# GpSimd takes the key-number sums of the product-key search, one head behind VectorE

## The chip, the cores and the metric

The kernel runs on one core of a Trainium2 chip. The metric is device time in microseconds (us) of one launch; the runs before the change gave a median of 5031.31 us.

## What is computed

One layer of a streaming encoder is run for 512 prompt frames and 32 frames of a second request group, 544 tokens in all: a DeltaNet branch beside an attention branch, a cross-attention into a memory, and then a mixer with 128x128 single-neuron experts, of which every token takes sixteen for each of eight heads. Only the mixer matters here:

```python
def peer_block(xb, w_q, sub_keys, u_tab, v_tab):
    n = xb.shape[0]
    q = (xb @ w_q).reshape(n, PEER_HEADS, 2, PEER_HALF)
    s = jnp.einsum('nhpc,hpkc->nhpk', q, sub_keys.astype(q.dtype)).astype(jnp.float32)
    v1, i1 = lax.top_k(s[:, :, 0], PEER_TOPK)
    v2, i2 = lax.top_k(s[:, :, 1], PEER_TOPK)
    cand = (v1[..., :, None] + v2[..., None, :]).reshape(n, PEER_HEADS, PEER_TOPK * PEER_TOPK)
    cidx = (i1[..., :, None] * PEER_N_KEYS + i2[..., None, :]).reshape(n, PEER_HEADS, PEER_TOPK * PEER_TOPK)
    best, sel = lax.top_k(cand, PEER_TOPK)
    eidx = jnp.take_along_axis(cidx, sel, axis=-1)
    gate = jax.nn.softmax(best, axis=-1)
    u = jnp.take(u_tab, eidx, axis=0)
    hid = jax.nn.gelu(jnp.einsum('nd,nhkd->nhk', xb, u.astype(xb.dtype)).astype(jnp.float32))
    coef = (gate * hid).astype(xb.dtype)
    return jnp.einsum('nhk,nhkd->nd', coef, jnp.take(v_tab, eidx, axis=0).astype(xb.dtype))
```

## The kernel before, in words

TensorE multiplies every weight tile in three products of rounded halves (high by high, high by low, low by high). ScalarE makes the high half of a 128x2048 tile (`round_e`, L1616) and VectorE the low half (`split_e`, L2169); TensorE may start on tile n once `split_e(n)` is done.

For the mixer most tokens are not gathered: 384 of them are multiplied with all 128 rows of experts (`row_tile`, L1250, 48 matmuls over 384 columns each), and 160 slots, 128 of the last tokens and 32 folded ones, are picked from memory row by row with indirect DMAs (`take_u`, L804, on GpSimd; `tail_dot`, L2334, on VectorE).

The place around the change is the search for the sixteen best pairs of keys. On TensorE, `queries_and_rows` runs eight times, once for each head i. It does, twice over (j = 0 and 1): a query tile (`query_tile`, L1241, 96 matmuls over 272 columns), a row tile, and then the scores of that half against the 128 keys (`scores`, L1261, 10 matmuls). In tile numbers, head i has the query tiles 4i and 4i+2 and the row tiles 4i+1 and 4i+3; the row tiles are rows 2i and 2i+1. Rows 16 to 23 follow alone as tiles 32 to 39.

VectorE runs a loop over the heads (seven passes and a copy written out for head 7), in which splits and the search alternate:

- `top_keys(i, 1)` waits for the scores of the head's second half and finds their sixteen best keys (first instruction a COPY, L2221); then `split_e(4i+5)`
- `candidates(i)` converts the key numbers to floats in `tif`, adds all 16x16 pairs into `cand` and begins their sorting; then `split_e(4i+6)`
- `best_of` finishes the sorting and writes for each winner which of sixteen first keys and which of sixteen second keys it has (`abf`)
- `top_keys(i, 2)` does the first half of the next head; then `split_e(4i+7)`
- `keys_of(0)`: an is_equal against 0..15 (L2273), a multiply by the key numbers (L2277) and a sum over sixteen (L2279), all over 128x1280; then `split_e(4i+8)`, and `keys_of(1)`

The results stand in `slots`. ScalarE, after each row tile, applies Gelu into one of two `hid` buffers (`row_out`, L1706) and rounds the next tile. GpSimd sends each row of `hid` to memory (`save_hid`, L785); `row_out(r)` waits for the landing of row r-2 (`hid_out`). After row 19 ScalarE takes the exponentials of `best` (L1731), VectorE makes the softmax, the gather numbers and the semaphore `idx`, and only then does `split_e(37)` for row 21. GpSimd waits for `idx` before the first pick.

Of the kernel before, what the change touches and what calls it, by code (L numbers as in the profile page):

```python
# [14 lines left out]
ACT = mybir.ActivationFunctionType  # L15
ALU = mybir.AluOpType
AX = mybir.AxisListType

P = 128
# [6 lines left out]
HEADS = 8  # L26
# [11 lines left out]
TOPK = 16  # L38
QT = 5
# [65 lines left out]
ROW_P = ROW_C - 3  # L105
# [20 lines left out]
def program(nc, t):  # L126
    with ExitStack() as ctx:
        def sem(name):
            return ctx.enter_context(nc.semaphore(name))
# [33 lines left out]
        ident, ones, iota = cst("ident"), cst("ones"), cst("iota")  # L163
# [25 lines left out]
        consts_in, x_in, mem_in = sem("consts_in"), sem("x_in"), sem("mem_in")  # L189
# [10 lines left out]
        def upto(count, reg=None, per=0):  # L200

            return count if reg is None else reg * per + count
# [132 lines left out]
        s = {n: sem("gdn_" + n) for n in names}  # L335
# [131 lines left out]
        def hi_slot(n, reg=None):  # L467
# [7 lines left out]
        hid_t, e = view(arena, e, 1, PICKS)  # L475
        coef_t, e = view(arena, e, 1, PICKS)
        gate_t, hid_t, coef_t = gate_t[:, 0, :], hid_t[:, 0, :], coef_t[:, 0, :]
        assert e <= KD * NT
        qps, e = view(arena, BIG, 2, NT)
        cand, e = view(arena, e, QT, TOPK * TOPK)  # L480
# [12 lines left out]
        assert e <= BIG + OAB_N, e  # L493
        tv4, tif4 = (v.rearrange("p q (s n) -> p q s n", s=2) for v in (tv, tif))
        abf, slots = abf.rearrange("p a (q n) -> p a q n", q=QT), slots.rearrange("p (j q) n -> p j q n", j=3)
        zs = zs[:, 0, :]
        tiu = ctx.enter_context(nc.sbuf_tensor("tiu", [P, QT, 2 * TOPK], U32))
        selu = ctx.enter_context(nc.sbuf_tensor("selu", [P, 3, QT, TOPK], U32))
        eidx = ctx.enter_context(nc.sbuf_tensor("eidx", [P, P], U32))
        pk = {n: sem("peer_" + n) for n in  # L500
              "keys_in qs s sev top gexp sl slT slTe eq g gev gfree hTp hTe idx x_in".split()}

        x_idx = selu[0:NS].rearrange("p a q n -> p (a q n)")[:, 0:P]
        eidx_x = tiu[:, 0, 0:EXTRA]
# [41 lines left out]
        q_free, hid_free, hid_ready = sem("q_free"), sem("hid_free"), sem("hid_ready")  # L546
        hid_out, g_out = [sem("hid_out0"), sem("hid_out1")], [sem("g_out0"), sem("g_out1")]
        u_picked, v_picked = [sem(f"u_picked{b}") for b in range(2)], [sem(f"v_picked{b}") for b in range(4)]
        dotted, hid_act, tail_sum, tail_T = sem("dotted"), sem("hid_act"), sem("tail_sum"), sem("tail_T")
        hidv_in, gatv_in = [sem(f"hidv_in{b}") for b in range(2)], [sem(f"gatv_in{b}") for b in range(2)]  # L550
        c_ready, c_rounded, c_split = sem("c_ready"), sem("c_rounded"), sem("c_split")
        y_full, y_free, y_out = sem("y_full"), sem("y_free"), sem("y_out")
# [126 lines left out]
        def _(pool):  # L679
# [101 lines left out]
            def save_hid(r, reg=None, per=0):  # L781
                dst = t["hid"][r] if reg is None else \
                    t["hid"][bass.ds(reg * per + r, 1)].rearrange("o p n -> p (o n)")
                pool.wait_ge(hid_ready, upto(r + 1, reg, per))
                pool.dma_start(dst, hid[:, r % 2, :]).then_inc(hid_out[r % 2], 16)  # L785

            with pool.Fori(0, (ROW_P - 1) // 2) as i:
                for q in range(2):
                    save_hid(q, i, 2)
            pool.wait_ge(pk["idx"], 1)  # L790
            for n in range(4):
                rows_n, cols_n = slice(EXTRA * n, EXTRA * (n + 1)), slice(EXTRA * n, EXTRA * (n + 1))
# [37 lines left out]
        def _(pe):  # L830
# [445 lines left out]
            for r in range(ROW_B, ROW_C):  # L1276
                row_tile(r + 16, r)
                if r == ROW_C - 3:
                    pe.wait_ge(pk["sl"], 1)
                    for j in range(3):  # L1280
                        for q in range(3):
                            mm = nc.tensor.transpose(psum[:, 4 + j, q * P:(q + 1) * P], slots[:, j, q, :], ident)
                    mm.then_inc(pk["slT"], 1)
                if r == ROW_C - 2:
                    pe.wait_ge(pk["slTe"], 1)
                    pe.wait_ge(h_made, 5)
                    for k in range(KD):
                        mm = nc.tensor.matmul(psum[:, 4 + k // 4, (k % 4) * P:(k % 4 + 1) * P],
                                              hx[:, k, :], ident, start=True, stop=True)
                    mm.then_inc(pk["hTp"], 1)  # L1290
# [76 lines left out]
        def _(act):  # L1367
# [358 lines left out]
            for r in range(ROW_B, ROW_C):  # L1726
                row_out(r + 16, r)
                round_e(r + 18)
                if r == ROW_C - 5:
                    act.wait_ge(pk["top"], 1)  # L1730
                    nc.scalar.activation(best, best, ACT.Exp).then_inc(pk["gexp"], 1)  # L1731
                if r == ROW_C - 3:
                    act.wait_ge(pk["slT"], 1)
                    nc.scalar.activation(slotT, psum[:, 4:7, 0:ND], ACT.Copy)
                    act.drain().then_inc(pk["slTe"], 1)
                if r == ROW_C - 2:
                    act.wait_ge(pk["hTp"], 5)
                    nc.scalar.activation(htok_x, psum[:, 4:8, :].rearrange("p b (k n) -> p (b k) n", k=4), ACT.Copy)\
                        .then_inc(pk["hTe"], 1)
# [21 lines left out]
            for r in range(ROW_C, NKEY):  # L1761
                row_out(r + 16, r)
                round_e(r + 18)
                if r in (NKEY - 5, NKEY - 2):
                    round_c((r - (NKEY - 5)) // 3)
                if r < ROW_D:
                    for g in range(2):
                        gate_out(2 * (r - ROW_C) + g)
                if r == ROW_DOTS:
                    act.wait_ge(dotted, PICKS)  # L1770
                    nc.scalar.activation(hid_t, hid_t, ACT.Gelu_apprx_tanh).then_inc(hid_act, 1)
            def dense_square(n):
                act.wait_ge(x_tile, 2 * KD + n + 1)
                if n >= 3:
# [33 lines left out]
        def _(dve):  # L1808
# [358 lines left out]
            def split_e(n, reg=None, per=0):  # L2167
                dve.wait_ge(w_rounded, upto(W_BEFORE + n + 1, reg, per))
                nc.vector.tensor_tensor(e_lo[n % R], e_raw[n % R], as_f32(hi_slot(n, reg)), ALU.subtract)\  # L2169
                    .then_inc(w_split, 1)  # L2170
# [96 lines left out]
                nc.vector.tensor_copy(abf, selu[:, 1:3])  # L2267
                dve.drain()

            def keys_of(a, cols):  # L2270
                four = [P, QT, TOPK, TOPK]
                eq4 = eqb.rearrange("p (q k) j -> p q k j", q=QT)
                nc.vector.tensor_tensor(eq4, abf[:, a].unsqueeze(3).to_broadcast(four),  # L2273
                                        iota[:, 0:TOPK].unsqueeze(1).unsqueeze(1).to_broadcast(four),
                                        ALU.is_equal)
                dve.drain()
                nc.vector.tensor_tensor(eq4, eq4, tif4[:, :, a, :].unsqueeze(2).to_broadcast(four), ALU.mult)  # L2277
                dve.drain()
                nc.vector.tensor_reduce(slots[:, a, :, cols], eq4, AX.X, ALU.add)  # L2279
                dve.drain()  # L2280

            top_keys(0, 0)
            split_e(3)
# [1 line left out]
            with dve.Fori(0, HEADS - 1) as i:  # L2285
                cols = bass.ds(i * TOPK, TOPK)
                top_keys(i, 1)
                split_e(5, i, 4)
                candidates(i)
                split_e(6, i, 4)  # L2290
                best_of(cols)
                top_keys(i, 2)
                split_e(7, i, 4)
                keys_of(0, cols)
                split_e(8, i, 4)
                keys_of(1, cols)
            cols = slice((HEADS - 1) * TOPK, HEADS * TOPK)
            top_keys(HEADS - 1, 1)
            split_e(33)
            candidates(HEADS - 1)  # L2300
            split_e(34)
            best_of(cols)
            split_e(35)
            for a in range(2):
                keys_of(a, cols)
            dve.sem_inc(pk["top"], 1)
            split_e(36)

            dve.wait_ge(pk["gexp"], 1)
            nc.vector.tensor_reduce(zs, best.rearrange("p q (h k) -> p (q h) k", k=TOPK), AX.X, ALU.add)  # L2310
            dve.drain()
            nc.vector.reciprocal(zs, zs)
# [1 line left out]
            nc.vector.tensor_tensor(slots[:, 2].rearrange("p q (h k) -> p (q h) k", k=TOPK),  # L2314
                                    best.rearrange("p q (h k) -> p (q h) k", k=TOPK),
                                    zs.unsqueeze(2).to_broadcast([P, QT * HEADS, TOPK]), ALU.mult)
            dve.drain().then_inc(pk["sl"], 1)
            nc.vector.scalar_tensor_tensor(out=hid_t[:, 0:TAIL], in0=slots[:, 0, Q_TAIL, :], scalar=float(NKEY),
                                           in1=slots[:, 1, Q_TAIL, :], op0=ALU.mult, op1=ALU.add)
# [60 lines left out]
            for r in range(ROW_C, NKEY):  # L2380
                if r < ROW_D:
                    for g in range(2):
                        one_hots(2 * (r - ROW_C) + g)
                split_e(r + 17)
                if r in (NKEY - 4, NKEY - 1):
                    split_c((r - (NKEY - 4)) // 3)
                for k in tail_slots(r):
                    if k == TAIL:
                        dve.wait_ge(pk["hTe"], 5)
                    tail_dot(k)  # L2390
                if r == ROW_DOTS:
                    dve.wait_ge(hid_act, 1)
                    dve.wait_ge(pk["x_in"], 16 * 8)
                    nc.vector.tensor_tensor(coef_t, hid_t, gate_t, ALU.mult)
                    dve.drain()
                    coefficients(0)
                if r == NKEY - 3:
                    coefficients(1)
# [227 lines left out]
```

## Time and profile before

| | us |
|---|---|
| median of 3 runs | 5031.31 (5028.31 to 5032.72) |
| the profiled execution, its time | 5025.87 |
| its span | 5024.3 |
| TensorE busy | 4917.6 (98%) |
| VectorE busy | 3129.6 (62%) |
| ScalarE busy | 1600.2 (32%) |
| GpSimd busy | 706.1 (14%) |
| mean granted clock of TensorE | 0.993 |

Times in the rows below are counted from the start of the span. A matmul's busy time includes its pipeline, so consecutive matmuls overlap and a busy share of 98% is no statement on how well the engine is used; what is read here is where it stood idle and for whom. The search fills 2513 to 2863 us of the span.

### The profile page before, as it was taken

The numbers are of one execution on the slowest core, as the hardware profiler recorded it, in microseconds if no ns is written. First come the engines' busy times: TensorE is split into PE (matmuls) and PEld (weight loads), VectorE is DVE, ScalarE is ACT, GpSimd is POOL, SyncE is SP. The second block draws the span as 40 slices with busy tenths as digits, with TensorE's granted clock in tenths as the row PEclk, the third lists the DMA queues.
The fourth block names the chain that finished last, engine by engine and source line by source line (L and its number), as shares of the span: only waits on it lengthen the run. The fifth ranks groups of instructions, "written<-read, shape, count | busy, mean of one in ns | idle before, by whom it ended". The sixth has DMA issues, their size and how long they took to land.

```text
span 5024.3 us, 83155 instructions
## 1 busy us (share of the span) xinstructions
PE 4917.6 (98%) x35827; PEld 4767.0 (95%) x35827; DVE 3129.6 (62%) x3935; ACT 1600.2 (32%) x1769; POOL 706.1 (14%) x606
## 2 busy tenths in 40 slices
PE   8999999999999999999899999999999999999998
PEld 7999999999999999989899999999999999999998
DVE  6555544444555343223489989987666677777777
ACT  4444323323444222122222234443222222222222
POOL 0000000000000000000000033333332222222221
PEclk9999999999999999999999999999999999999999
DMA  6422232223333432231322378988888899989995
GB/s 250 161 99 105 98 100 83 83 81 126 107 117 128 140 112 85 85 108 68 120 102 101 112 296 340 340 336 332 339 325 306 327 339 328 329 328 335 333 329 206
DMA packets 263067, 1010.01 MB, mean 201 GB/s; under 512 B 47760, under 2 KB 127760, under 8 KB 176784
## 3 DMA queue, kind: packets, MB, share of 16 engines
q1 hardware_dynamic: 177840, 547.93, 31.0%
q0 software_dynamic: 68832, 442.58, 23.3%
q10 hardware_dynamic: 16128, 15.60, 0.9%
q8 instruction: 207, 3.39, 0.3%
q14 instruction: 60, 0.49, 0.0%
HBM read 918.77 MB, written 87.24 MB: 200 GB/s over the span
## 4 chain that ended last, share of the span: by engine, by line
PE 76%; DVE 13%; DMA 6%; issue 2%; DVEq 2%; ACT 1%; POOL 1%; ACTq 0%; SPq 0%; PEldq 0%; POOLq 0%
PE psum L1328 20%; PE psum L941 13%; PE psum L1138 12%; PE psum L1250 10%; PE psum L912 7%; PE psum L1155 4%; DMA arena<-in_u,eidx 3%; DVE e_lo L2169 3%; DMA tmp<-in_u,eidx 1%; PE psum L889 1%; DVE arena L2334 1%; DVE tmp L2334 1%; DVE tmp L2363 1%; PE psum L873 1%; DVE tmp L2358 1%
## 5 line engine op out<-in xcount | busy, mean ns | idle before, releaser
L2169 DVE TENSOR_TENSOR e_lo<-ring,e_hi 128x2048 fp32r<-128x2048 f32 x270 | 618.9, 2292 | 319.7 <-ACT e_hi L1616 305.8
L1616 ACT ACTIVATE e_hi<-ring 128x2048 fp32r<-128x2048 f32 x270 | 517.7, 1918 | 799.4 <-PE psum L1328 650.3
L1250 PE MATMUL psum<-h_hi,e_hi 128*128 128x384 f32 x2032 | 696.0, 343 | 24.7 <-DVE e_lo L2169 24.6
L1328 PE MATMUL psum<-c_hi,e_hi 128*128 128x384 f32 x2048 | 685.6, 335 | 7.4 <-issue 3.7
L1250 PE MATMUL psum<-h_hi,e_lo 128*128 128x384 f32 x2048 | 689.5, 337 | 0.0
L1250 PE MATMUL psum<-h_lo,e_hi 128*128 128x384 f32 x2032 | 686.0, 338 | 0.0
L1328 PE MATMUL psum<-c_lo,e_hi 128*128 128x384 f32 x2048 | 684.3, 334 | 0.0
L1328 PE MATMUL psum<-c_hi,e_lo 128*128 128x384 f32 x2048 | 684.3, 334 | 0.0
L941 PE MATMUL psum<-p_hi,e_lo 128*128 128x272 f32 x1792 | 518.1, 289 | 0.0
L1250 PEld LDWEIGHTS psum<-h_hi,e_hi 128*128 128x128 f32 x2032 | 382.9, 188 | 29.8 <-DVE e_lo L2169 15.9
L1328 PEld LDWEIGHTS psum<-c_hi,e_hi 128*128 128x128 f32 x2048 | 384.4, 188 | 12.6 <-issue 9.4
L1250 PEld LDWEIGHTS psum<-h_hi,e_lo 128*128 128x128 f32 x2048 | 385.4, 188 | 0.0
L1328 PEld LDWEIGHTS psum<-c_hi,e_lo 128*128 128x128 f32 x2048 | 384.5, 188 | 0.0
L1328 PEld LDWEIGHTS psum<-c_lo,e_hi 128*128 128x128 f32 x2048 | 384.5, 188 | 0.0
L1250 PEld LDWEIGHTS psum<-h_lo,e_hi 128*128 128x128 f32 x2032 | 382.9, 188 | 0.0
L2408 DVE SCALAR_TENSOR_TENSOR arena<-arena 128x2048 f32<-128x2048 f32 x158 | 370.8, 2347 | 4.8 <-issue 0.5
L941 PEld LDWEIGHTS psum<-p_hi,e_lo 128*128 128x128 f32 x1792 | 339.2, 189 | 0.0
L824 POOL DMA_INDIRECT arena<-in_v,eidx x128 | 232.8, 1819 | 608.1 <-DVEq L2410 596.6
L1706 ACT ACTIVATE tmp<-psum 128x384 f32<-128x384 f32 x128 | 62.8, 490 | 763.4 <-PE psum L1250 755.5
L1823 DVE TENSOR_TENSOR e_lo<-ring,w_hi 128x2048 fp32r<-128x2048 f32 x92 | 210.6, 2289 | 138.1 <-ACT w_hi L1378 136.1
L941 PE MATMUL psum<-p_hi,f_hi 128*128 128x272 f32 x896 | 276.5, 309 | 0.7 <-ACT arena L1477 0.7
L941 PE MATMUL psum<-p_hi,w_hi 128*128 128x272 f32 x896 | 269.2, 300 | 0.0
(476 smaller groups left out, 10326.4 us busy)
## 6 DMA issues: line engine op xcount, KB each, us to landing
ring<-in_weights SPq DMA_DIRECT2D x200, 1024.0 KB, 4.9
ring<-in_uT SPq DMA_DIRECT2D x128, 1024.0 KB, 6.6
ring<-in_v SPq DMA_DIRECT2D x128, 1024.0 KB, 8.7
hid<-tmp POOLq DMA_DIRECT2D x128, 192.0 KB, 6.7
gates<-arena POOLq DMA_DIRECT2D x12, 2048.0 KB, 12.9
arena<-hid SPq DMA_DIRECT2D x32, 768.0 KB, 10.4
arena<-gates SPq DMA_DIRECT2D x32, 768.0 KB, 14.8
gate_in<-tmp ACTq DMA_DIRECT2D x64, 136.0 KB, 4.6
```

The costliest lines, as they stand in the source:

```text
L824: pool.indirect_dma_start(pick_v[n % 4], None, experts, bass.IndirectOffsetOnAxis(index_of((n + TAIL) % PICKS), 0))\
L912: mm = nc.tensor.matmul(acc[j % 2][:, b, :], a, x[:, k, b * HN:(b + 1) * HN], start=(k == 0 and n == 0), stop=(k == KD - 1 and n == 2))
L941: mm = nc.tensor.matmul(psum[:, b, 0:HN], a, x[:, k, tok], start=(k == 0 and n == 0), stop=(k == KD - 1 and n == 2))
L1138: mm = nc.tensor.matmul(acc[j % 2][:, b, :], w, x[:, k, b * HN:(b + 1) * HN], start=(k == 0 and n == 0), stop=(k == KD - 1 and n == 2))
L1155: mm = nc.tensor.matmul(dst[:, b, :], a, x[:, k, b * HN:(b + 1) * HN], start=(k == 0 and n == 0), stop=(k == HEADS - 1 and n == 2))
L1250: mm = nc.tensor.matmul(psum[:, 2 + r % 2, 0:ND], w, h[:, c, 0:ND], start=(c == 0 and i == 0), stop=(c == KD - 1 and i == 2))
L1328: mm = nc.tensor.matmul(psum[:, d, 0:ND], w, c[p // 2][:, 2 * (p % 2) + r, :], start=(first and r == 0 and j == 0), stop=(last and r == 1 ...
L1616: nc.scalar.activation(hi_slot(n, reg), e_raw[n % R], ACT.Copy).then_inc(w_rounded, 1)
L1823: nc.vector.tensor_tensor(e_lo[slot], ring[:, slot, :], as_f32(hi_of(n)), ALU.subtract)\
L2169: nc.vector.tensor_tensor(e_lo[n % R], e_raw[n % R], as_f32(hi_slot(n, reg)), ALU.subtract)\
L2334: nc.vector.scalar_tensor_tensor(out=row, in0=row, scalar=1.0, in1=token, op0=ALU.mult, op1=ALU.mult, accum_out=hid_t[:, k:k + 1])\
L2408: nc.vector.scalar_tensor_tensor(out=total, in0=pick_v[n % 4], scalar=coef_t[:, k:k + 1], in1=total, op0=ALU.mult, op1=ALU.add)
```

## The change

The is_equal of both halves stays on VectorE, in a new function `matches`, which stands right behind `best_of`. The multiply and the sum over sixteen go to GpSimd, where the sum is four adds of halves (8, 4, 2, 1). For that the second half has a buffer of its own: it uses `cand`, which is free at that point. GpSimd works on head i-1 between the saves of rows 2i and 2i+1. Two semaphores tie the engines: `abf` (matches of a head are done) and `keyed` (a head's key numbers are in `slots`; VectorE waits for it ahead of `candidates`, which overwrites `tif` and `cand`). For head 7 GpSimd does its part between the saves of rows 16 and 17. Three semaphores are merged into others.

```diff
+        equal = [eqb.rearrange("p (q k) j -> p q k j", q=QT), cand.rearrange("p q (k j) -> p q k j", k=TOPK)]
...
-            with pool.Fori(0, (ROW_P - 1) // 2) as i:
-                for q in range(2):
-                    save_hid(q, i, 2)
+            four = [P, QT, TOPK, TOPK]
+
+            def keys_of(cols, head, reg=None):
+                pool.wait_ge(pk["abf"], upto(head + 1, reg, 1))
+                for a, eq4 in enumerate(equal):
+                    nc.gpsimd.tensor_tensor(eq4, eq4, tif4[:, :, a, :].unsqueeze(2).to_broadcast(four), ALU.mult)
+                    for n in (8, 4, 2):
+                        pool.drain()
+                        nc.gpsimd.tensor_tensor(eq4[:, :, :, 0:n], eq4[:, :, :, 0:n], eq4[:, :, :, n:2 * n], ALU.add)
+                    pool.drain()
+                    nc.gpsimd.tensor_tensor(slots[:, a, :, cols].unsqueeze(3), eq4[:, :, :, 0:1], eq4[:, :, :, 1:2],
+                                            ALU.add)
+                pool.drain().then_inc(pk["keyed"], 1)
+
+            pool.sem_inc(pk["keyed"], 1)
+            for r in range(2):
+                save_hid(r)
+            with pool.Fori(1, HEADS) as i:
+                save_hid(0, i, 2)
+                keys_of(bass.ds(i * TOPK - TOPK, TOPK), -1, i)
+                save_hid(1, i, 2)
+            save_hid(2 * HEADS)
+            keys_of(slice((HEADS - 1) * TOPK, HEADS * TOPK), HEADS - 1)
+            for r in range(2 * HEADS + 1, ROW_P - 1):
+                save_hid(r)
...
-                    act.wait_ge(pk["top"], 1)
-                    nc.scalar.activation(best, best, ACT.Exp).then_inc(pk["gexp"], 1)
+                    act.wait_ge(pk["sl"], 1)
+                    nc.scalar.activation(best, best, ACT.Exp).then_inc(pk["tact"], 1)
...
-            def keys_of(a, cols):
+            def matches():
                 four = [P, QT, TOPK, TOPK]
-                eq4 = eqb.rearrange("p (q k) j -> p q k j", q=QT)
-                nc.vector.tensor_tensor(eq4, abf[:, a].unsqueeze(3).to_broadcast(four),
-                                        iota[:, 0:TOPK].unsqueeze(1).unsqueeze(1).to_broadcast(four),
-                                        ALU.is_equal)
-                dve.drain()
-                nc.vector.tensor_tensor(eq4, eq4, tif4[:, :, a, :].unsqueeze(2).to_broadcast(four), ALU.mult)
-                dve.drain()
-                nc.vector.tensor_reduce(slots[:, a, :, cols], eq4, AX.X, ALU.add)
-                dve.drain()
+                for a, eq4 in enumerate(equal):
+                    nc.vector.tensor_tensor(eq4, abf[:, a].unsqueeze(3).to_broadcast(four),
+                                            iota[:, 0:TOPK].unsqueeze(1).unsqueeze(1).to_broadcast(four),
+                                            ALU.is_equal)
+                dve.drain().then_inc(pk["abf"], 1)
...
                 split_e(5, i, 4)
+                dve.wait_ge(pk["keyed"], i + 1)
                 candidates(i)
                 split_e(6, i, 4)
                 best_of(cols)
+                matches()
                 top_keys(i, 2)
                 split_e(7, i, 4)
-                keys_of(0, cols)
                 split_e(8, i, 4)
-                keys_of(1, cols)
...
             split_e(34)
             best_of(cols)
+            matches()
             split_e(35)
-            for a in range(2):
-                keys_of(a, cols)
-            dve.sem_inc(pk["top"], 1)
+            dve.sem_inc(pk["sl"], 1)
             split_e(36)
 
-            dve.wait_ge(pk["gexp"], 1)
+            dve.wait_ge(pk["tact"], 1)
...
+            dve.wait_ge(pk["keyed"], HEADS + 1)
             dve.drain().then_inc(pk["sl"], 1)
```

The code order moves instructions on VectorE. The place is the second half of a pass of its loop, from the last step of `best_of` (a CAST) to the loop's branch. Before, with `top_keys(i, 2)` cut to its first and last rows:

```order
L2267 CAST arena<-selu 128x160
L2221 COPY arena<-psum 32x128 [waits peer_s]
...
L2235 MAX_INDEX tiu<-arena 32x8
L2169 TENSOR_TENSOR e_lo_58<-ring,e_hi_72 128x2048 [waits w_rounded]
L2273 TENSOR_TENSOR arena<-arena,const 128x1280
L2277 TENSOR_TENSOR arena<-arena 128x1280
L2279 TENSOR_REDUCE arena<-arena 128x5x16
L2169 TENSOR_TENSOR e_lo_55<-ring,e_hi_71 128x2048 [waits w_rounded]
...
L2285 COMPARE_AND_BRANCH
```

The same place now:

```order
L2290 CAST arena<-selu 128x160
L2296 TENSOR_TENSOR arena<-arena,const 128x1280 x2
L2244 COPY arena<-psum 32x128 [waits peer_s]
...
L2258 MAX_INDEX tiu<-arena 32x8
L2192 TENSOR_TENSOR e_lo_58<-ring,e_hi_72 128x2048 [waits w_rounded]
...
L2192 TENSOR_TENSOR e_lo_55<-ring,e_hi_71 128x2048 [waits w_rounded]
...
L2304 COMPARE_AND_BRANCH
```

The two compares (L2273 before, L2296 now) stood behind the first of the two splits and now stand ahead of it, and ahead of `top_keys(i, 2)`; the multiplies and the reductions are gone.

GpSimd, behind its loop, from the save of row 16 on, now:

```order
L786 DMA hid<-tmp 128x384 [waits hid_ready]
L793 TENSOR_TENSOR arena<-arena 128x1280 [waits peer_abf]
L796 TENSOR_TENSOR arena<-arena 128x80x8
L796 TENSOR_TENSOR arena<-arena 128x80x4
L796 TENSOR_TENSOR arena<-arena 128x80x2
L798 TENSOR_TENSOR arena<-arena 128x5x16
...
L786 DMA hid<-tmp 128x384 [waits hid_ready] x3
L816 DMA tiu<-selu 32x32 [waits peer_idx]
```

Before, the saves of rows 17 to 19 followed that of row 16 with nothing between; now ten arithmetic instructions stand there (the five shown, twice).

## Rows read from the trace of the kernel before

**Rows 1.** The page: busy time, share of the span and instructions of each engine

```profile
PE 4917.6 (98%) x35827; PEld 4767.0 (95%) x35827; DVE 3129.6 (62%) x3935; ACT 1600.2 (32%) x1769; POOL 706.1 (14%) x606
```

**Rows 2.** Waits of TensorE, 2500 to 2880 us: us in total, times, longest

```profile
PE psum L1250 <- DVE e_lo L2169: 11.8, 7, 2.6
```

**Rows 3.** Busy by stretch, passes of VectorE's loop: length, PE, PEld, DVE, ACT, POOL, clock, DMA

```profile
2536.70:2582.36 45.66, 45.66 (x324) 45.02 (x325) 42.78 (x140) 11.24 (x9) 1.63 (x3) 1.00 0.32 113
2582.36:2628.02 45.66, 44.35 (x313) 43.49 (x313) 42.83 (x140) 9.90 (x8) 1.08 (x2) 1.00 0.30 105
```

**Rows 4.** Timeline of VectorE: start, us, line, operation, idle before and for whom

```profile
2536.69 0.28 DVE L2221 COPY arena<-psum 32x128 f32<-32x128 f32 x1 [4.63 <-PE psum L1261]
2543.72 2.29 DVE L2169 TENSOR_TENSOR e_lo<-ring,e_hi 128x2048 fp32r<-128x2048 f32 x1 [0.16 <-issue]
2553.70 2.29 DVE L2169 TENSOR_TENSOR e_lo<-ring,e_hi 128x2048 fp32r<-128x2048 f32 x1 [0.16 <-issue]
2560.77 0.28 DVE L2221 COPY arena<-psum 32x128 f32<-32x128 f32 x1
2567.78 2.29 DVE L2169 TENSOR_TENSOR e_lo<-ring,e_hi 128x2048 fp32r<-128x2048 f32 x1
2569.99 1.48 DVE L2273 TENSOR_TENSOR arena<-arena,const 128x1280 f32<-128x1280 f32 x1
2571.55 1.49 DVE L2277 TENSOR_TENSOR arena<-arena 128x1280 f32<-128x1280 f32 x1
2573.22 1.49 DVE L2279 TENSOR_REDUCE arena<-arena 128x1280 f32 x1 [0.17 <-issue]
...
2613.44 2.29 DVE L2169 TENSOR_TENSOR e_lo<-ring,e_hi 128x2048 fp32r<-128x2048 f32 x1
```

**Rows 5.** Timeline of ScalarE: L1706 after a row tile, L1699 after a query tile

```profile
2535.46 0.49 ACT L1706 ACTIVATE tmp<-psum 128x384 f32<-128x384 f32 x1 [5.72 <-PE psum L1250]
2557.33 0.49 ACT L1706 ACTIVATE tmp<-psum 128x384 f32<-128x384 f32 x1 [5.63 <-PE psum L1250]
2570.78 0.63 ACT L1699 ACTIVATE arena<-psum 128x544 f32<-128x544 f32 x1 [10.87 <-PE psum L1241]
...
2624.52 0.49 ACT L1706 ACTIVATE tmp<-psum 128x384 f32<-128x384 f32 x1 [7.25 <-PE psum L1250]
...
2852.46 0.49 ACT L1706 ACTIVATE tmp<-psum 128x384 f32<-128x384 f32 x1 [7.49 <-PE psum L1250]
...
2875.10 0.49 ACT L1706 ACTIVATE tmp<-psum 128x384 f32<-128x384 f32 x1 [10.21 <-PE psum L1250]
...
2892.02 0.49 ACT L1706 ACTIVATE tmp<-psum 128x384 f32<-128x384 f32 x1 [5.85 <-PE psum L1250]
```

**Rows 6.** Chain that ended last, 2520 to 3950 us: start, us, what (three pieces)

```profile
2862.51 2.30 DVE e_lo L2169
...
3470.24 2.21 DVE e_lo L2169
...
3472.58 438.47 PE psum L1250 x2496
```

**Rows 7.** Timeline of TensorE at three idle stretches, with what ended them

```profile
1616.45 0.52 PE L1155 MATMUL psum<-ob_hi,w_hi 128*128 128x272 f32 x2 [2.27 <-DVE ob_lo L2082]
...
2615.78 0.44 PE L1250 MATMUL psum<-h_hi,e_hi 128*128 128x384 f32 x1 [1.31 <-DVE e_lo L2169]
...
2864.86 0.69 PE L1250 MATMUL psum<-h_hi,e_hi 128*128 128x384 f32 x1 [2.58 <-DVE e_lo L2169]
```

**Rows 8.** Busy by stretch behind two of them; the clock is the third number from the end

```profile
1616.00:1619.50 3.50, 3.05 (x24) 3.06 (x25) 3.50 (x7) 2.77 (x4) 2.00 (x3) 1.00 0.55 164
...
2864.86:2868.27 3.41, 3.41 (x11) 3.41 (x12) 3.34 (x8) 0.03 (x1) 0.00 (x0) 0.51 0.63 255
```

**Rows 9.** Groups of GpSimd by form: busy us, mean ns, idle before

```profile
L705 POOL MEMSET H<- 128x1024 f32 x1 | 1.0, 972 | 0.0
L688 POOL MEMSET tmp<- 128x9 f32 x1 | 0.1, 126 | 0.0
L696 POOL DMA_DIRECT2D qkv<-arena x3 | 2.7, 899 | 0.6 <-POOLq L693 0.6
```

**Rows 10.** Line L785, saves of hid, 2500 to 2900 us

```profile
DMA to landing us min/median/max: 4.2/4.5/4.9
```

**Rows 11.** Line L2334: duration in ns min/median/max, first and last start

```profile
L2334 DVE SCALAR_TENSOR_TENSOR tmp<-tmp,arena x64: 2282/2288/2294, 2910.2 to 3671.5; 128x2048 f32<-128x2048 f32 x64
```

More of the change, by code:

```diff
@@ L500, in program @@
         pk = {n: sem("peer_" + n) for n in
-              "keys_in qs s sev top gexp sl slT slTe eq g gev gfree hTp hTe idx x_in".split()}
+              "keys_in qs s sev abf keyed tact sl slT slTe eq g gev gfree hTp hTe idx x_in".split()}
         x_idx = selu[0:NS].rearrange("p a q n -> p (a q n)")[:, 0:P]
@@ L548, in program @@
         u_picked, v_picked = [sem(f"u_picked{b}") for b in range(2)], [sem(f"v_picked{b}") for b in range(4)]
-        dotted, hid_act, tail_sum, tail_T = sem("dotted"), sem("hid_act"), sem("tail_sum"), sem("tail_T")
+        dotted, tail_sum, tail_T = sem("dotted"), sem("tail_sum"), sem("tail_T")
         hidv_in, gatv_in = [sem(f"hidv_in{b}") for b in range(2)], [sem(f"gatv_in{b}") for b in range(2)]
@@ L1278, in _ @@
                 if r == ROW_C - 3:
-                    pe.wait_ge(pk["sl"], 1)
+                    pe.wait_ge(pk["sl"], 2)
                     for j in range(3):
@@ L1770, in _ @@
                     act.wait_ge(dotted, PICKS)
-                    nc.scalar.activation(hid_t, hid_t, ACT.Gelu_apprx_tanh).then_inc(hid_act, 1)
+                    nc.scalar.activation(hid_t, hid_t, ACT.Gelu_apprx_tanh).then_inc(pk["tact"], 1)
             def dense_square(n):
@@ L2299, in _ @@
             split_e(33)
+            dve.wait_ge(pk["keyed"], HEADS)
             candidates(HEADS - 1)
@@ L2391, in _ @@
                 if r == ROW_DOTS:
-                    dve.wait_ge(hid_act, 1)
+                    dve.wait_ge(pk["tact"], 2)
                     dve.wait_ge(pk["x_in"], 16 * 8)
```

## The prediction

> **What bounds the kernel now.** I read the page first: TensorE is busy for 98% of the span [rows 1], so only time in which it stands idle, or runs at a lower clock, can be won or lost. Then I asked for whom it waits during the search. From 2500 to 2880 us it waits 11.8 us in seven pieces, all at a row tile and all for a split of VectorE [rows 2]. The table by stretch shows why: one pass of VectorE's loop takes 45.66 us with 42.8 us of it busy, the rest pauses between dependent steps [rows 3]. TensorE could do a head faster: two undisturbed row tiles end 21.87 us apart (2535.46 and 2557.33) [rows 5], so a head is 43.74 us. The loop is bound by VectorE's load, by 1.9 us a head. The chain of waits agrees: it lies on VectorE up to the split at 2862.51 [rows 6].
>
> But load isn't VectorE's only limit. Every pass begins with `top_keys(i, 1)`, which needs scores that TensorE makes at the end of the same head, and TensorE's second row tile of the next head needs `split_e(4i+7)` out of that same pass. That is a circle through both engines, and the first pass shows its length, since VectorE came to it idle (4.63 us, for the scores) [rows 4]. I count from s, the start of that pass, 2536.69. The split of tile 7 ends at 2567.78 + 2.29 = 2570.07, so s + 33.4. TensorE has finished the query tile in front when ScalarE takes it, at 2570.78 [rows 5], so s + 34.1. The margin in front of that row tile is 0.7 us. This is the number on which the change turns.
>
> **Part 1, the load.** Each head loses two multiplies and two reductions on VectorE, start to start 1.67 us and about 1.63 us (2571.55 to 2573.22, and 1.6 to the next split) [rows 4], 6.6 us together. A pass then has 39.0 us of work against TensorE's 43.74. Load no longer binds. If nothing else did, the stalls of rows 5 to 15, six of 1.6 to 1.9 us and 10.9 together, would go.
>
> **Part 2, the move.** The two compares stay, but they now stand ahead of `top_keys(i, 2)` and `split_e(4i+7)`, not behind it. A compare takes 1.56 us to the start of a dependent step, and one without a pause behind it starts its successor 0.08 us before its end (2567.78 + 2.29 against 2569.99) [rows 4]; two cost 1.41 + 1.56 = 3.0 us. The split ends at s + 36.4. The margin of 0.7 becomes an idle TensorE of 2.3 to 2.4 us. Closing the circle: from a late split's end to the evacuation of its row tile 8.8 us (2613.44 + 2.29 = 2615.73 to 2624.52), and from there to the next s 1.2 us (2535.46 to 2536.69) [rows 4, 5]. One head is 36.4 + 8.8 + 1.2 = 46.4 us, where it is 45.66 now. VectorE will be idle for 7 us in each pass, and the kernel still gets slower.
>
> Row 15 is evacuated at 2536.69 + 7 x 46.4 - 1.2 = 2860.3, now 2852.46 [rows 5]: **+7.8 us**.
>
> **Part 3, the clock.** After an idle stretch of 2.58 us TensorE's granted clock was 0.51 for 3.4 us, which is the lower of its two levels; after 2.27 us it stayed at 1.00 [rows 7, 8]. The fall cost 2875.10 - 2864.80 = 10.3 us to the row's evacuation instead of 8.8, so 1.5 us. My seven idle stretches lie between those two, which bounds the term by 0 and 10.5 us. I take four falls of seven: **+6 us**.
>
> **Part 4, GpSimd's time.** No arithmetic of GpSimd stands in this trace. Per head it gets ten instructions over 2 x (1280 + 640 + 320 + 160 + 80) = 4960 elements. The nearest row is its MEMSET, 972 ns for 1024 elements, one stream [rows 9]. One stream gives 4.7 us, the lower end; two inputs and an output as three streams give 14.1 us. Ten starts at the price of the smallest MEMSET (0.13) add 1.3, and ten pauses at the 0.6 us that one drain cost there [rows 9] would bring it to 21, the upper end. I take P = 16 us, three streams and short pauses, because an instruction that reads two tensors is nearer to three streams than to one. The Trainium skill (GPSIMD Engine Reference, Elementwise — side-by-side cycle accounting) has a two-input add of 2048 elements at 4497 ns; an estimate from it is 11 us, and the sum below would be 5 us smaller. No row here shows it.
>
> Inside the loop P is covered. GpSimd starts at s + 27.1 (the second `top_keys` starts at s + 24.1 now [rows 4], plus 3.0), when row 2i+2 has long been saved, and `keyed` is wanted only after the next pass's first split, at s + 46.4 + 9.3. That leaves 28 us. The save of the odd row behind it is ready at s + 45, after GpSimd is done.
>
> **Part 5, the end of the search.** Without a loop behind them the row tiles come every 8.4 us, and the cover is gone. From the s of head 7: splits 33 and 34 end at 9.3 and 19.3 as in the first pass [rows 4], the compares end at 27.1, split 35 at 29.3, and row 19 could be evacuated at 38.1. From row 15 to row 19 that is 39.3 us against 39.56 now [rows 5]: -0.2 us, as the late splits of rows 17 to 19 (about 0.8, 1.5 and 1.5 us) replace the 2.58 and its clock. But row 17's save is queued on GpSimd behind head 7's ten instructions, and `row_out(19)` waits for its landing, since there are two `hid` buffers. GpSimd is done at 27.1 + 16 = 43.1, the save lands 4.5 us later [rows 10], at 47.6, not 38.1: **+9.5 us**. Who waits behind `row_out(19)`: ScalarE's rounding of tile 37, the exponentials, through them VectorE's `idx` and split 37, and so TensorE's row 21 and all picks.
>
> **Is it given back?** From the picks on, the chain of waits lies on DMA and VectorE until 3470.24, and from 3472.58 on TensorE [rows 6]; both begin at `idx`. TensorE's own long stop at row 21 is hidden behind them, the later `idx` isn't. I count no return.
>
> **Sum:** 7.8 - 0.2 + 9.5 + 6 = +23.1 us. The profiled execution took 5025.87 us, so 5049.0; the median of the runs is 5.4 us above it, so **5054**. Merged semaphores and the extra waits cost nothing that shows.
>
> **Rivals.**
>
> *GpSimd holds VectorE up.* If a GpSimd instruction in flight keeps a two-input VectorE instruction from starting, split 4i+7 (wanted at s + 34.1) meets the second multiply of GpSimd. That multiply is 3 x 1280 x 0.95 ns = 3.6 us, half of it on average 1.8 us, on the circle in each of seven heads: +12.6. The idle stretches are then 4 us and the clock falls in all seven: 10.5 instead of 6. At the end split 35 goes first and GpSimd is 2.3 us later. Sum 7.8 - 0.2 + 11.8 + 12.6 + 10.5 = +42.5, which is 5074. For it: nothing in this trace. Against it: nothing but silence, since the two-input dot products keep to 2282 to 2294 ns while GpSimd issues DMAs [rows 11], but no GpSimd arithmetic here reads SBUF. I give it 0.35. The Trainium skill (SBUF — State Buffer, SBUF: two separate sides) says that a VectorE instruction with two SBUF inputs and a GpSimd instruction that reads SBUF exclude each other for a whole instruction. By that rule this rival happens.
>
> *GpSimd is quick.* If P is below 6.5 us, row 17 is saved in time, and without a fall of the clock +7.6 remains: 5039, within what can't be told from no change (0.2% of 5031 is 10 us). It needs one stream's speed. 0.08.
>
> *GpSimd is slow.* At P above 28 us `keyed` comes late and adds to each head. At 35 us: 7 x 7 = 49 in the loop, 28 at the end, about 5120. That is over twice my figure. 0.07.
>
> *Faster.* VectorE's load decides and the circle doesn't: then a head is 43.74 us, the 10.9 us go, row 17's late split with its clock (2.9 us) too, and P is short: -14 us, 5017. It decides where the compares add less than 0.7 us ahead of split 4i+7. Two compares at 1.4 us each contradict it. 0.05.
>
> **How the numbers follow.** Forecast 0.45, with a range of its own from 5039 (P small, no fall) to 5064 (P 21, seven falls). The range reaches from there to the first rival, 5038 to 5078, and leaves out the slow and the fast case and a little of each tail. Faster by over 0.2% is 0.05, within 0.2% is 0.08, slower 0.87.
>
> **What would show it.** Passes of VectorE 46.4 us or longer, with an idle wait for TensorE's L1261 in each. Waits of TensorE for a split in all odd rows from 3 to 15, 2.3 us each (over 3.5 us is the first rival, and the split would then start late without a semaphore to blame). `row_out(19)` waiting for a DMA of `hid`, about 9 us. Wrong would be passes of 43.7 us, or a GpSimd part that ends before s + 34.

## The result, and the profile after

The changed kernel takes 5080.13 us (median of 5, 5076.27 to 5083.78); the kernel before took 5028.36 us beside it (median of 5, 5028.24 to 5032.72). The ratio is 1.0098, with a 95% interval from 1.0087 to 1.0109: slower, by 51.8 us. The profiled execution took 5076.27 us, with a span of 5074.7 us and a mean granted clock of 0.987. The first line of the page, to be read against [rows 1]:

```profile
PE 4934.7 (97%) x35827; PEld 4784.0 (94%) x35827; DVE 3111.4 (61%) x3903; ACT 1600.4 (32%) x1769; POOL 835.1 (16%) x686
```

VectorE has 32 instructions less and only 18 us less busy time. The removed work is 32 x 1.49 = 47.7 us [rows 4]; what filled the other 30 is seen below. TensorE is busy for 17 us more with the same 35827 matmuls, so it ran slower for part of the time.

ScalarE's `row_out` takes each row tile as soon as TensorE has finished it, so its starts serve as a clock for the search. Row 1 to row 15 (seven heads) took 317.0 us and takes 354.8; row 15 to row 19 (the end of the search) took 39.6 us and takes 50.9. Together that is 49.1 us of the 50.4 between the two profiled executions; from row 19 to the end of the span it was 2132.3 and is 2136.7, while row 1 comes some 3 us earlier. In the loop, one head and a half, then row 15:

```profile
2580.76 0.49 ACT L1729 ACTIVATE tmp<-psum 128x384 f32<-128x384 f32 x1 [10.36 <-PE psum L1273]
2602.63 0.49 ACT L1729 ACTIVATE tmp<-psum 128x384 f32<-128x384 f32 x1 [5.64 <-PE psum L1273]
2631.57 0.49 ACT L1729 ACTIVATE tmp<-psum 128x384 f32<-128x384 f32 x1 [12.74 <-PE psum L1273]
...
2887.16 0.49 ACT L1729 ACTIVATE tmp<-psum 128x384 f32<-128x384 f32 x1 [13.10 <-PE psum L1273]
...
2938.03 0.49 ACT L1729 ACTIVATE tmp<-psum 128x384 f32<-128x384 f32 x1 [19.16 <-DMA hid<-tmp]
```

The first gap is 21.87 us, an undisturbed row tile; the second is 28.94. A head has become 50.8 us, and up to 51.2 further on; only the first is shorter, at 48.4 (2532.33 to 2580.76). The waits of TensorE from 2500 to 2880 us, which answer to [rows 2], say for whom:

```profile
PE psum L1273 <- DVE e_lo L2192: 32.8, 7, 5.0
```

Seven waits as before, but up to 5.0 us long where they were up to 2.6: 2.88 us in the first head, 4.97 to 5.01 in the other six. The timeline of VectorE through the same head (it answers to [rows 4]):

```profile
2581.99 0.28 DVE L2244 COPY arena<-psum 32x128 f32<-32x128 f32 x1 [8.69 <-PE psum L1284]
...
2605.97 2.89 DVE L2296 TENSOR_TENSOR arena<-arena,const 128x1280 f32<-128x1280 f32 x2
2609.05 0.28 DVE L2244 COPY arena<-psum 32x128 f32<-32x128 f32 x1 [0.19 <-issue]
...
2616.07 4.89 DVE L2192 TENSOR_TENSOR e_lo<-ring,e_hi 128x2048 fp32r<-128x2048 f32 x1
...
2620.88 3.62 DVE L2192 TENSOR_TENSOR e_lo<-ring,e_hi 128x2048 fp32r<-128x2048 f32 x1
...
2632.80 0.28 DVE L2244 COPY arena<-psum 32x128 f32<-32x128 f32 x1 [8.30 <-PE psum L1284]
...
2915.23 8.58 DVE L2192 TENSOR_TENSOR e_lo<-ring,e_hi 128x2048 fp32r<-128x2048 f32 x2
```

VectorE idles for 8.3 to 8.7 us in each pass, waiting for scores: load no longer binds it. But the split that TensorE wants takes 4.89 us at 2616.07, and the one behind it 3.62, where either took 2.29 [rows 4]. No wait stands in front of the first: the time lies inside the instruction. GpSimd's timeline at the same moment, and at the end of the search:

```profile
2608.98 2.94 POOL L793 TENSOR_TENSOR arena<-arena 128x1280 f32<-128x1280 f32 x1 [4.60 <-DVEq L2299]
2612.24 3.15 POOL L796 TENSOR_TENSOR arena<-arena 128x640 f32<-128x640 f32 x3 [0.33 <-issue]
2615.64 0.32 POOL L798 TENSOR_TENSOR arena<-arena 128x80 f32 x1 [0.25 <-issue]
2615.92 2.88 POOL L793 TENSOR_TENSOR arena<-arena 128x1280 f32<-128x1280 f32 x1
2618.95 6.87 POOL L796 TENSOR_TENSOR arena<-arena 128x640 f32<-128x640 f32 x3
2626.05 0.32 POOL L798 TENSOR_TENSOR arena<-arena 128x80 f32 x1 [0.23 <-issue]
...
2915.23 2.90 POOL L793 TENSOR_TENSOR arena<-arena 128x1280 f32<-128x1280 f32 x1 [16.83 <-DVEq L2299]
...
2932.27 0.32 POOL L798 TENSOR_TENSOR arena<-arena 128x80 f32<-128x80 f32 x1
2933.21 1.12 POOL L786 DMA_DIRECT2D hid<-tmp  x2 [0.62 <-issue]
```

The second multiply of GpSimd started 0.15 us ahead of the split and ended at 2618.80. The split ended at 2616.07 + 4.89 = 2620.96, which is 2.2 us later, close to its own undisturbed length. Then it is GpSimd's turn: its three adds take 6.87 us beside the splits, where the same three took 3.15 without them. The COPY at 2609.05 reads one tensor (from PSUM), beside the first multiply, and keeps its 0.28 us.

The first head differs, and that is a test of the phase. GpSimd and then VectorE:

```profile
2560.55 2.93 POOL L793 TENSOR_TENSOR arena<-arena 128x1280 f32<-128x1280 f32 x1 [4.59 <-DVEq L2299]
2566.75 6.85 POOL L796 TENSOR_TENSOR arena<-arena 128x640 f32<-128x640 f32 x3 [3.27 <-issue]
...
2574.13 2.94 POOL L793 TENSOR_TENSOR arena<-arena 128x1280 f32<-128x1280 f32 x1
```

```profile
2567.63 5.66 DVE L2192 TENSOR_TENSOR e_lo<-ring,e_hi 128x2048 fp32r<-128x2048 f32 x2
```

Here GpSimd pauses for 3.27 us behind its first multiply instead of 0.33; the profile names nothing that it waits for. Its second multiply then starts only behind both splits. They meet the adds instead, and take 5.66 us together where two undisturbed ones take 4.5. TensorE's wait is 2.88 us, 2 us shorter than in the other heads.

Last, TensorE behind the held split, and what its clock did in the second and the last head (stretch, length, PE, PEld, DVE, ACT, POOL, then the clock), to be read against [rows 7, 8]:

```profile
2621.01 0.69 PE L1273 MATMUL psum<-h_hi,e_hi 128*128 128x384 f32 x1 [4.98 <-DVE e_lo L2192]
...
2920.33 0.69 PE L1273 MATMUL psum<-h_hi,e_hi 128*128 128x384 f32 x1 [4.06 <-DVE e_lo L2192]
...
2948.53 0.69 PE L1273 MATMUL psum<-h_hi,e_hi 128*128 128x384 f32 x1 [8.76 <-DVE e_lo L2192]
```

```profile
2621.12:2624.53 3.41, 3.41 (x11) 3.41 (x12) 3.38 (x1) 0.00 (x0) 3.27 (x2) 0.50 0.00 0
2876.24:2881.00 4.76, 4.76 (x15) 4.76 (x16) 3.48 (x1) 0.00 (x0) 4.48 (x3) 0.50 0.00 0
```

### The profile page after: what moved, and what is told of

It reads as the page before. It is cut to its first block, busy times and chain, and to the rows that moved or that the text cites. A ratio compares the mean times of both kernels' runs of the same rounds, so it can differ in the third digit from the quotient of the medians.

```text
span 5074.7 us, 83234 instructions
## 1 busy us (share of the span) xinstructions
PE 4934.7 (97%) x35827; PEld 4784.0 (94%) x35827; DVE 3111.4 (61%) x3903; ACT 1600.4 (32%) x1769; POOL 835.1 (16%) x686
## 4 chain that ended last, share of the span: by engine, by line
PE 77%; DVE 11%; DMA 6%; issue 2%; DVEq 2%; ACT 1%; POOL 1%; POOLq 0%; ACTq 0%; SPq 0%; PEldq 0%
PE psum L1351 20%; PE psum L964 13%; PE psum L1161 11%; PE psum L1273 11%; PE psum L935 8%; PE psum L1178 4%; DMA arena<-in_u,eidx 3%; DVE e_lo L2192 2%; DMA tmp<-in_u,eidx 2%; PE psum L912 1%; DVE arena L2354 1%; DVE tmp L2354 1%; DVE tmp L2383 1%; PE psum L896 1%; DVE tmp L2378 1%
## 5 line engine op out<-in xcount | busy, mean ns | idle before, releaser
L2192 DVE TENSOR_TENSOR e_lo<-ring,e_hi 128x2048 fp32r<-128x2048 f32 x270 | 647.2, 2399 | 326.8 <-ACT e_hi L1639 314.1
## 6 DMA issues: line engine op xcount, KB each, us to landing
arena<-gates SPq DMA_DIRECT2D x32, 768.0 KB, 14.6
```

## The experiments

After the result two theories stood. **The hold**: the forecast's circle is there, and each head adds a split that GpSimd's multiply keeps waiting. **Order only**: the moved compares do it all, and the long split is a matter of the record. Seven kernels tell these apart, and part from them the end of the search. Each was timed against the kernel before on its own chip. Gaps are again between starts of `row_out`, each in the profiled execution:

| kernel | row 1 to 15 | row 15 to 19 | sum against before | ratio to before, 95% |
|---|---|---|---|---|
| before | 317.0 | 39.6 | | |
| changed | 354.8 | 50.9 | +49.1 | 1.0098 (1.0087 to 1.0109) |
| x5_compares_ahead_alone | 335.3 | 39.1 | +17.8 | 1.0042 (1.0029 to 1.0055) |
| x3_no_arithmetic | 335.1 | 39.2 | +17.7 | 1.0039 (1.0024 to 1.0053) |
| x4_memsets | 335.6 | 52.7 | +31.7 | 1.0054 (1.0036 to 1.0071) |
| x1_compares_behind | 311.4 | 51.1 | +5.9 | 1.0009 (0.9999 to 1.0019) |
| x2_save17_first | 355.8 | 44.2 | +43.5 | 1.0080 (1.0063 to 1.0097) |
| x6_order_and_saves | 311.4 | 38.7 | -6.5 | 0.9993 (0.9985 to 1.0002) |
| x7_half_on_gpsimd | 320.0 | 40.6 | +4.0 | 1.0015 (1.0006 to 1.0024) |

**x5_compares_ahead_alone.** The kernel before, with the order of the change alone; multiplies and sums stay on VectorE:

```diff
                 best_of(cols)
+                matches()
                 top_keys(i, 2)
                 split_e(7, i, 4)
                 keys_of(0, cols)
                 split_e(8, i, 4)
                 keys_of(1, cols)
```

(`keys_of` has lost its is_equal; the tail is changed alike, and half 1 uses `cand`.)

> The kernel before with one edit: the two compares of a head stand together behind best_of, ahead of the next top_keys and split 4i+7, as in the change, and everything else stays on VectorE; GpSimd does no arithmetic. Theory (circle, and the clock falls behind each idle stretch of 2.4 us): heads take 47.9 us, from row 1 to row 15 335 us where the kernel before takes 317.0, total +17 to +20 us, near that of the one without arithmetic. Rival (VectorE's load, not the order, sets the loop, and the work is the same): heads stay at 45.6 us and the total is within 5 us of before.

Measured: 5052.79 us, 22.9 above the kernel before where 17 to 20 were expected (the interval, 14.6 to 27.7, holds that); the loop is as expected. All splits of the loop keep their length (line, count, duration in ns min/median/max):

```profile
L2169 DVE TENSOR_TENSOR e_lo<-ring,e_hi x24: 2291/2293/2294, 2570.2 to 2840.5; 128x2048 fp32r<-128x2048 f32 x24
```

TensorE waits in each head, as the forecast's circle says:

```profile
PE psum L1250 <- DVE e_lo L2169: 16.4, 7, 2.4
```

And behind such a wait the clock is at its lower level (1.2 GHz, 0.50 in the table) for 3.3 us (2574.05 to 2577.35), then back:

```profile
2574.05:2577.35 3.30, 3.30 (x12) 3.30 (x12) 3.15 (x2) 0.00 (x0) 0.00 (x0) 0.50 0.15 57
2577.35:2580.00 2.65, 2.65 (x17) 2.65 (x16) 2.48 (x3) 0.00 (x0) 0.00 (x0) 0.98 0.00 0
```

A head is 21.87 + 26.04 = 47.9 us, and seven heads gain 18.3 us. The clock fell in seven of seven: from the end of each late split to `row_out` it is 10.3 us (2572.47 to 2582.81 in the first head), where it was 8.8 with the clock at its higher level. That is 1.5 us a head, some 10.5 together, and leaves close to the 7.8 of the circle. The order alone makes the kernel slower, with GpSimd as it was.

**x3_no_arithmetic.** The change with GpSimd's ten instructions left out (one multiply of a single column stands in their place), the waits and the order kept. The key numbers are constants, so the picks behind the search are of other rows:

```diff
-                for a, eq4 in enumerate(equal):
-                    nc.gpsimd.tensor_tensor(eq4, eq4, tif4[:, :, a, :].unsqueeze(2).to_broadcast(four), ALU.mult)
...
+                tick = eqb[:, 0, 0:1]
+                nc.gpsimd.tensor_tensor(tick, tick, tick, ALU.mult)
                 pool.drain().then_inc(pk["keyed"], 1)
```

> The changed kernel with GpSimd's multiplies and adds left out (one instruction on one column takes their place, the key numbers are filled in once as 0 to 127, so the picks and gates aren't the reference's); order and waits as in the change. Theory (circle): split 4i+7 takes 2.3 us and ends at s + 36.4, TensorE idles 2.3 us ahead of every second row tile, heads take 46.4 us, or 48 where the clock falls behind that idle; row 19 isn't held. Total 5036 to 5050, slower than before without any GpSimd arithmetic. Rival (the order of VectorE costs nothing, all of the loss is GpSimd's): heads take 43.7 us and the total is 5010 to 5018.

Measured: 5051.97 us, 2 above the range that was expected. The loop is that of x5 to 0.2 us, although here VectorE is spared the multiplies and sums and there it has them. That is the circle's mark: the 6.6 us of load per pass that are taken away change nothing. Waits (the eighth, of 0.7 us, is row 17's) and lengths of the splits:

```profile
PE psum L1270 <- DVE e_lo L2189: 17.4, 8, 2.4
```

```profile
L2189 DVE TENSOR_TENSOR e_lo<-ring,e_hi x24: 2291/2292/2294, 2567.8 to 2838.0; 128x2048 fp32r<-128x2048 f32 x24
```

It also prices what GpSimd's arithmetic adds to the changed kernel: 354.8 - 335.1 = 19.7 us in the loop and 50.9 - 39.2 = 11.7 at the end. "Order only" has fallen.

**x4_memsets.** As x3, with GpSimd at work for longer than in the change (18.8 us a head, 2608.73 to 2627.50), but all of it memsets, which only write:

```diff
+                for a, eq4 in enumerate(equal * 3):
+                    nc.gpsimd.memset(eq4, 0.0)
+                    for n in (8, 4, 2):
+                        pool.drain()
+                        nc.gpsimd.memset(eq4[:, :, :, 0:n], 0.0)
+                    pool.drain()
+                    nc.gpsimd.memset(eq4[:, :, :, 0:1], 0.0)
```

> As the one without arithmetic, but in the place of each multiply and add GpSimd runs MEMSETs over the same elements, three times over, so that it writes without reading for about 15 us a head and is still busy when split 4i+7 starts (key numbers filled in as before, so not the reference's picks). Theory A (an instruction of GpSimd that reads SBUF is what holds a split up): the splits take 2.3 us each, heads as without arithmetic. Theory B (any GpSimd instruction that touches SBUF does): splits 4i+7 take 2.5 to 4 us. In both row 19 is held by the save of row 17, for 7 to 9 us.

Measured: 5061.24 us, ratio 1.0054. The two timelines overlap, VectorE's and then GpSimd's:

```profile
2663.78 2.29 DVE L2197 TENSOR_TENSOR e_lo<-ring,e_hi 128x2048 fp32r<-128x2048 f32 x1
...
2666.57 2.29 DVE L2197 TENSOR_TENSOR e_lo<-ring,e_hi 128x2048 fp32r<-128x2048 f32 x1 [0.50 <-ACT e_hi L1644]
```

```profile
2663.19 1.20 POOL L796 MEMSET arena<- 128x1280 f32 x1
2664.50 1.11 POOL L799 MEMSET arena<- 128x640 f32 x2
2666.29 1.21 POOL L796 MEMSET arena<- 128x1280 f32 x1
```

```profile
L2197 DVE TENSOR_TENSOR e_lo<-ring,e_hi x24: 2291/2293/2294, 2567.9 to 2838.4; 128x2048 fp32r<-128x2048 f32 x24
```

Not one of 24 splits is longer, though 12 of them (4i+7 and 4i+8) stand beside memsets, and the loop is x3's to 0.5 us. At the end the price is there again (52.7 instead of 39.2, more than the 7 to 9 us expected), since row 17's save stands behind the memsets as it did behind the arithmetic. So a busy GpSimd doesn't hold VectorE; one whose instructions read SBUF does (with two inputs here; one input was not run). By the Trainium skill (SBUF — State Buffer, SBUF: two separate sides) a GpSimd instruction that reads SBUF and a VectorE instruction with two SBUF inputs share a read port, which the first to start has for its whole length. The traces agree: 2291 to 2294 ns beside memsets, 4.89 us behind a multiply, and a COPY that keeps its 0.28 us.

**x1_compares_behind.** The change with `matches()` behind `split_e(7, i, 4)`, where the compare of half 0 stood before:

```diff
                 best_of(cols)
-                matches()
                 top_keys(i, 2)
                 split_e(7, i, 4)
+                matches()
                 split_e(8, i, 4)
```

> The changed kernel with the two compares moved behind split 4i+7 in the loop; the end of the search stays as changed. Theory (a circle through both engines binds, GpSimd's arithmetic lengthens it): the split of tile 4i+7 ends at s + 33.4 again, GpSimd starts 2.3 us after it and meets no split on the circle, heads take 43.8 to 45 us where they took 51.1, the loop is 42 to 50 us shorter than the changed kernel's, and what remains is the end of the search, about +11 us. Total 5028 to 5036. Rival (GpSimd simply slows VectorE or TensorE wherever they run together): heads stay at 48 us or more, total above 5055.

Measured: 5036.48 us, ratio 1.0009: moving one call has brought the loss from 51.8 us to 5.4, at the upper end of what was expected. The loop is now 5.6 us faster than before, though not the 10.9 of all its stalls. VectorE's timeline shows what is left:

```profile
2661.09 5.03 DVE L2192 TENSOR_TENSOR e_lo<-ring,e_hi 128x2048 fp32r<-128x2048 f32 x1 [0.19 <-issue]
...
2678.41 0.23 DVE L2262 CAST arena<-tiu 128x128 f32<-128x128 uint32 x1 [0.96 <-POOLq L800]
```

Split 4i+8 is held instead (5.03 us) but has slack. GpSimd starts later and `keyed` is 0.96 us late for `candidates`. The later heads are 44.45 us. That `keyed` accounts for the 0.7 us above 43.74 is read from the trace, and no run took it away. The end of the search is unchanged at 51.1 us.

**x2_save17_first.** The change with row 17's save ahead of head 7's arithmetic:

```diff
             save_hid(2 * HEADS)
+            save_hid(2 * HEADS + 1)
             keys_of(slice((HEADS - 1) * TOPK, HEADS * TOPK), HEADS - 1)
```

> The changed kernel with row 17 of hid saved ahead of head 7's arithmetic on GpSimd. Theory (ScalarE's wait for that save makes the end of the search late): the loop stays at 51.1 us a head; ScalarE takes row 19 39 to 43 us after row 15, not 50.9, its wait for a DMA of hid goes, total 9 to 11 us under the changed kernel, about 5070. Rival (idx waits for GpSimd's last sums anyway): no more than 3 us are won, since VectorE then waits for keyed ahead of idx for as long.

Measured: 5074.60 us, ratio 1.0080. The stretch shrinks by 6.7 us, less than expected (44.2 us, not 39 to 43). GpSimd and VectorE:

```profile
2922.53 2.89 POOL L793 TENSOR_TENSOR arena<-arena 128x1280 f32<-128x1280 f32 x1 [7.47 <-DVEq L2300]
```

```profile
2922.54 8.58 DVE L2193 TENSOR_TENSOR e_lo<-ring,e_hi 128x2048 fp32r<-128x2048 f32 x2
```

```profile
2923.60 0.49 ACT L1730 ACTIVATE tmp<-psum 128x384 f32<-128x384 f32 x1 [7.32 <-PE psum L1274]
...
2938.67 0.49 ACT L1730 ACTIVATE tmp<-psum 128x384 f32<-128x384 f32 x1 [12.50 <-PE psum L1274]
```

`row_out(19)` no longer waits for a DMA but for TensorE, which comes 15.1 us after row 18. Split 35 is released by the same compares as GpSimd's first multiply, starts 0.01 us behind it and is held. So two things are at work in the 11.3 us of the end: the save, whose move brings 6.7, and a held split that the save had hidden. Without GpSimd's arithmetic the stretch is 39.2 us (x3), 5.0 less than here.

**x6_order_and_saves.** Both mended: x1's order, `split_e(35)` ahead of `matches()` in the tail, and the saves of rows 16 to 18 ahead of head 7's arithmetic:

```diff
-            save_hid(2 * HEADS)
+            for r in range(2 * HEADS, 2 * HEADS + 3):
+                save_hid(r)
             keys_of(slice((HEADS - 1) * TOPK, HEADS * TOPK), HEADS - 1)
...
             best_of(cols)
-            matches()
             split_e(35)
+            matches()
```

> The changed kernel with both halves mended: in the loop the compares stand behind split 4i+7, at the end behind split 35, and rows 17 and 18 are saved ahead of head 7's arithmetic. Theory: loop as with the compares behind alone, heads 44.5 us, row 1 to row 15 311 us; row 15 to row 19 37.6 us with no wait for a DMA of hid (50.9 in the changed kernel); idx comes up to 3 us late because of keyed. Total 3 to 6 us under before. Rival (held splits move to another place and cost as much there): row 15 to 19 stays above 42 us, total above before.

Measured: 5026.51 us beside 5029.85 of the kernel before on the same chip, ratio 0.9993 (0.9985 to 1.0002). The stretch from row 15 to row 19 is 38.7 us and ends at no wait for a DMA. The search is 6.5 us shorter in the profiled execution; in the total the interval holds 1. It undoes the whole loss, and isn't shown to be faster than before.

**x7_half_on_gpsimd.** As x6, but half 0 is multiplied and summed on VectorE, behind `split_e(8, i, 4)`:

```diff
-                for a, eq4 in enumerate(equal):
+                for a, eq4 in enumerate(equal[1:], 1):
...
                 split_e(8, i, 4)
+                first_keys(cols)
```

> As the one with order and saves mended, but GpSimd does only the second half's key numbers (five instructions a head, 6.8 us) and VectorE the first half's multiply and reduction, behind split 4i+8. Theory: VectorE's pass is 42.3 us of work, under TensorE's 43.74, keyed is never waited for, so heads take 43.8 us and row 1 to row 15 306 to 307 us (317.0 before); row 15 to 19 37 to 38 us; total 11 to 14 us under before. Rival (two multiplies and reductions more a head than GpSimd saves keep VectorE the bound): heads 44.5 us or more, total no better than the one with both halves on GpSimd.

Measured: 5037.46 us, ratio 1.0015, slower than x6. The expectation failed. VectorE and GpSimd in one head:

```profile
2614.59 5.02 DVE L2193 TENSOR_TENSOR e_lo<-ring,e_hi 128x2048 fp32r<-128x2048 f32 x1 [0.19 <-issue]
...
2619.53 2.82 DVE L2304 TENSOR_TENSOR arena<-arena 128x1280 f32<-128x1280 f32 x1
2622.53 1.49 DVE L2306 TENSOR_REDUCE arena<-arena 128x1280 f32 x1 [0.17 <-issue]
```

```profile
2614.51 2.94 POOL L793 TENSOR_TENSOR arena<-arena 128x1280 f32<-128x1280 f32 x1 [15.18 <-DVEq L2300]
2617.79 5.90 POOL L796 TENSOR_TENSOR arena<-arena 128x640 f32<-128x640 f32 x3 [0.33 <-issue]
```

The split is held for 2.7 us and VectorE's own multiply for 1.3 (2.82 instead of 1.49), so 4 us return to a pass whose work had been cut to 42.3. The later heads take 46.3 us: VectorE's load binds again. The reduction, one input, keeps its 1.49 us beside the same adds.

## Why the prediction was right, and where not

**The direction and the range.** Slower was right. The median lies 2 us above the range's end at 5078. The mechanism of the forecast happened in full, and the hold of the first rival came on top of it; 5074 was that rival's time. Its sign was right for the waits (over 3.5 us) and wrong for the split, which didn't start late but took longer.

**Part 1, the load: right.** VectorE idles in every pass (8.3 to 8.7 us against 7 forecast). In x3 the removed load is worth nothing as long as the circle stands.

**Part 2, the circle: right.** The idle stretch was forecast at 2.3 to 2.4 us and is 2.33 to 2.41 in x5 and x3. With the clock's 1.5 us a head, read from x5 and not from this sum, 317.0 + 7.8 + 10.5 = 335.3 is x5's loop to 0.1 us.

**Part 3, the clock: too small.** I took four falls of seven, 6 us. It was seven of seven, 10.5 us, the upper bound. The nearest rows were a 2.27 without a fall and a 2.58 with one [rows 7, 8], in different stages; 2.33 to 2.41 fell every time.

**Part 4, GpSimd's time: near, its cover right, its neighbour missed.** Undisturbed it is 13.9 us a head (2.9 for a multiply, 3.15 for three adds, 0.32 for the last), 17.4 beside the splits; I had 16. In the loop it never bound the changed kernel. But this part counted only what GpSimd costs itself. **This is the step that failed**: the hold on VectorE stood at zero in the sum and in a rival with 0.35. It is worth 19.6 us in the loop (354.8 less x5's 335.3): TensorE idles for 16.4 us more (32.8 against 16.4), and the other 3.2 go with a clock that stays low for longer behind the longer waits, for up to 4.76 us instead of 3.3. The rival priced 1.8, half a multiply, as if the meeting were random. It isn't: both engines start from the end of `matches`, VectorE has `top_keys` of 7.0 us ahead of its split and GpSimd one half of 6.95 us ahead of its second multiply, so in six heads of seven the split meets nearly the whole multiply and is 2.6 us longer. All of it lies on the circle. In the first head, where GpSimd came 3 us later, the gap is 26.57 us against x5's 26.04: 0.5 us more instead of 3.

**Part 5, the end: size nearly right, one detail wrong.** Forecast -0.2 + 9.5, measured +11.3. Row 17's save started at 2933.21 and `row_out(19)` at 2938.03, waiting for it. GpSimd's part took 17.4 us (2915.23 to 2932.59), not 16, because split 35 and its adds got in each other's way. The rival's "split 35 goes first" was wrong: it starts with GpSimd's multiply and is held (the 8.58 us at 2915.23), which x2 laid bare.

**The return: none, as counted.** Nothing behind row 19 shortened. From there to the end the profiled executions, before and after and the seven, differ from 2132 to 2146 us without following the edits, so where a difference of medians misses the table's sum (by up to 5 us: 22.9 against 17.8 in x5), no run shows the cause.

**The sum, redone:** 7.8 + 10.5 + 19.6 + 11.3 = 49.2 in place of 7.8 + 6 + 0 + 9.3 = 23.1. That the split's hold is the read and not the mere presence of GpSimd is shown by x4 against the changed kernel; that the phase decides the size is shown by the first head, in the changed kernel and again in x2 (a split of 2.80 us there), and by x1. Why GpSimd pauses for 3.27 us in that head stays open.

## What to carry to other kernels

Before work is taken off an engine, look whether a circle of dependences through it and its neighbour sets the pace: then the order of a pass counts, and two instructions of 1.5 us moved ahead of the one that is waited for cost more than 6.6 us of removed load bring. GpSimd isn't free time beside a VectorE that works with two inputs: price a meeting at up to a whole instruction, in both directions, and work out the phase instead of an average. And ask what else queues on the engine that takes the work: here a DMA save behind it made 6.7 us, and moving it cost nothing.

## What the runs showed that I had not expected

- A 128x2048 split of two inputs (2.29 us) took 4.87 to 5.05 us when a GpSimd multiply of 2.9 us had started up to 0.15 us ahead of it. GpSimd's three adds took 5.90 to 6.87 us beside VectorE's two-input instructions in the loops of the changed kernel and of x7, and 3.15 alone.
- Idle stretches of 2.33 to 2.41 us ahead of a row tile were followed by 2.8 to 3.7 us at the lower of TensorE's two levels (0.50) in all 14 cases of x5 and x3. In x5 the low stretch began 1.0 to 1.6 us after work had resumed (2572.53 and 2574.05 in the first head), in x3 within 0.5 us; behind a stretch of 4.98 us in the changed kernel it began at once (2621.01 and 2621.12). So the length of the wait alone doesn't tell when the clock falls.
- GpSimd needs 2.88 to 2.96 us for a multiply of 128x1280 where VectorE needs 1.49, and 0.32 us for an add of 128x80. Between dependent instructions it mostly pauses for 0.25 to 0.33 us, half of what the upper end of Part 4 allowed, but once for 3.27 us in the first pass.
